# Two norms leave the serial stretch ahead of a recurrence: the keys' norm goes into the input projection, the convolution's group norm into the recurrence's first chunk

## The edit

- The keys' norm: the columns of the projection are taken in the order convolution, `r`, `k`, low-rank (decay, rate, gate), `v`. During the last eight tiles (low-rank and `v`) one tile of `kk` is normed per two tiles: DVE forms `k * k_k` and ACT squares it behind the first, PE sums over a head behind the second, DVE clips and ACT makes the reciprocal root. DVE scales the tile when it begins the next one. All four go through the one buffer `rs`.
- The activations of the low-rank columns run when ACT has copied tile 21, not after the projection.
- The convolution's group norm: its eight sums over groups go behind the first decays and rates of the recurrence, in banks that stand free then; DVE subtracts the means between the first steps of chunk 0; ACT makes squares, logarithm and exponential ahead of chunk 0's first level; DVE scales after the first level, and ACT's Silu comes after the second.
- The recurrence's output is copied, not added, where a chunk writes its columns first, and the memset of `ht[:, 4:8]` is gone.

```diff
+def raw_tile(n):
+    return n - 8 if n < 16 else n - 4 if n < 20 else n - 12
...
-        for h in range(((2,) * 10 + (3, 1))[slot]):
+        for h in range(((2,) * 8 + (3, 1) + (2,) * 2)[slot]):
             yield "product", n, h
+            if n >= 16:
+                yield "key", (n - 16) // 2, n % 2
             n += 1
...
+        conv_tmp = [unit(17, 2)[:, 0:W], unit(19, 2)[:, 0:W], unit(31, 2)[:, 0:W], unit(35, 2)[:, 0:W]]
...  tensor engine
+                    if step == "key":
+                        if h:
+                            pe.wait_ge(kk_sq, w.next(kk_sq))
+                            product("dve", [(Cn("head_sum"), rs)])
+                        continue
...
+            def conv_norm(layer):
+                pe.wait_ge(conv_out, layer + 1)
                 for t in range(4):
-                    product("dve", [(Cn("head_sum"), scr[:, t, :])])
+                    if t >= 2:
+                        pe.wait_ge(conv_centred, 4 * layer + t - 1)
+                    for f, b in parts(layer == 0):
+                        mm = matmul(halves(t % 2)[b], Cn("head_mean"), f(ht[:, t, :]), start=True, stop=True)
+                    mm.then_inc(conv_mean, 1)
+                for t in range(4):
+                    pe.wait_ge(conv_sq, 4 * layer + t + 1)
+                    pe.wait_ge(conv_centred, 4 * layer + min(t + 3, 4))
+                    if t >= 2:
+                        pe.wait_ge(conv_log, 4 * layer + t - 1)
+                    for f, b in parts(layer == 0):
+                        mm = matmul(halves(t % 2)[b], Cn("head_mean"), f(conv_tmp[t]), start=True, stop=True)
+                    mm.then_inc(conv_var, 1)
...
                     else:
                         pe.wait_ge(r_xinit, c0 + i + 1)
+                        pe.wait_ge(conv_log, 4 * (layer + 1))
...
                 decays(0, "rate", (5, 4))
+                conv_norm(layer)
...
                 input_projection(layer)
-                group_norm(0, layer == 0)
-                key_norm()
...  vector engine
+            def scale_key(t):
+                dve.wait_ge(gstd, w.next(gstd))
+                for f, b in parts(True):
+                    ins = tt(f(kk[:, t, :]), f(kk[:, t, :]), f(rs), ALU.mult)
+                ins.then_inc(dve_chain, 1)
+                dve.wait_ge(dve_chain, w.next(dve_chain))
+            def start_key(layer, t):
+                if t:
+                    scale_key(t - 1)
+                ts(kk[:, t, :], rkv[:, 4 + t, :], V(f"k_k{layer}", t), None, ALU.mult).then_inc(kk_raw, 1)
+                dve.wait_ge(kk_raw, w.next(kk_raw))
+            def key_sum(layer, t):
+                j = banks.pair("dve")
+                dve.wait_ge(ready["dve"], banks.n["dve"])
+                for f, b in parts(True):
+                    ins = ts(f(rs), halves(j)[b], 1e-24, None, ALU.max)
+                ins.then_inc(freed["dve"], 1)
+                dve.wait_ge(freed["dve"], banks.n["dve"])
...
-                dve.memset(lo[64:65, 0:2, :], 1.0).then_inc(shifted, 1)
+                        if n == 19:
+                            dve.memset(lo[64:65, 0:2, :], 1.0).then_inc(shifted, 1)
+                scale_key(3)
                 conv_taps(layer, len(CONV_ORDER) - 4, len(CONV_ORDER))
...
+            def centre_conv(layer, t):
+                dve.wait_ge(conv_mean, 4 * layer + t + 1)
+                for f, b in parts(layer == 0):
+                    h = f(ht[:, t, :])
+                    ins = tt(h, h, halves(t % 2)[b], ALU.subtract)
+                ins.then_inc(conv_centred, 1)
+            def scale_conv(layer):
                 for t in range(4):
+                    dve.wait_ge(conv_std, 4 * layer + t + 1)
+                    for f, b in parts(layer == 0):
+                        ins = tt(f(ht[:, t, :]), f(ht[:, t, :]), f(conv_tmp[t]), ALU.mult)
+                    ins.then_inc(conv_scaled, 1)
+                dve.wait_ge(conv_scaled, 4 * layer + 4)
...
-                        ins = tt(y, ps[:, g], y, ALU.add)
+                        first = i < CS // 2 or CS <= i < CS + XS // 2
+                        ins = dve.tensor_copy(y, ps[:, g]) if first else tt(y, ps[:, g], y, ALU.add)
...
                 halves_of_tangents(0)
+                centre_conv(layer, 0)
+                centre_conv(layer, 1)
                 sums_of_decays(0)
+                centre_conv(layer, 2)
+                centre_conv(layer, 3)
                 keys(0)
...
                     level(i, 0)
+                    if i == 0:
+                        scale_conv(layer)
...
-                group_norm(0, layer == 0)
-                key_norm(layer)
                 dve.wait_ge(spilled, 16 * (layer + 1))
-                dve.memset(ht[:, 4:8, :], 0.0)
...  scalar engine
+            def key_norm():
+                banks.pair("dve")
+                act.wait_ge(freed["dve"], banks.n["dve"])
+                for f, b in parts(True):
+                    ins = fn(f(rs), f(rs), ACT.Ln)
+                ins.then_inc(logs, 1)
+                act.wait_ge(logs, w.next(logs))
+                for f, b in parts(True):
+                    ins = fn(f(rs), f(rs), ACT.Exp, scale=-0.5)
+                ins.then_inc(gstd, 1)
...
+                    if step == "key":
+                        if h:
+                            key_norm()
+                        else:
+                            act.wait_ge(kk_raw, w.next(kk_raw))
+                            fn(rs, kk[:, n, :], ACT.Square).then_inc(kk_sq, 1)
...
                         raw_column(layer, n - 8)
+                        if n == 21:
+                            low_rank()
...
+                squares_of_conv(0, 2)
                 powers(0)
+                squares_of_conv(2, 4)
+                deviations_of_conv()
                 for i in range(NCHUNK):
...
                     if i + 1 < NCHUNK:
                         powers(i + 1)
+                    if i == 0:
+                        scaled_conv()
```

More of the change, by code:

```diff
@@ L354, in build @@
         sq_grp = sem("sq_grp")
+        conv_mean = sem("conv_mean")
+        conv_centred = sem("conv_centred")
+        conv_sq = sem("conv_sq")
+        conv_var = sem("conv_var")
+        conv_log = sem("conv_log")
+        conv_std = sem("conv_std")
+        conv_scaled = sem("conv_scaled")
         gstd = sem("gstd")
@@ L776, in input_projection @@
                     a, b, owner = 128 * h, 128 * h + 128, "dve" if n in (2, 3, 6, 7) else "act"
-                    if n >= 20:
-                        a, b = ((0, 64), (64, 128), (128, 256), (0, 32))[n - 20]
+                    if 16 <= n < 20:
+                        a, b = ((0, 64), (64, 128), (128, 256), (0, 32))[n - 16]
                     product(owner, [(wt[:, k, a:b], ht[:, k, :]) for k in range(KT)], rows=b - a,
-                            used=int(h == (1 if n < 20 else 2 if n < 23 else 0)))
+                            used=int(h == (1 if n < 16 or n >= 20 else 2 if n < 19 else 0)))
             def group_norm(base, with_ctx):
-                if base == 0:
-                    pe.wait_ge(conv_out, w.next(conv_out))
                 for t in range(4):
@@ L789, in group_norm @@
                     product("act", [(Cn("head_mean"), scr[:, t, :])], with_ctx)
-            def key_norm():
-                pe.wait_ge(kk_sq, w.next(kk_sq))
+            def conv_norm(layer):
+                pe.wait_ge(conv_out, layer + 1)
                 for t in range(4):
-                    product("dve", [(Cn("head_sum"), scr[:, t, :])])
+                    if t >= 2:
[11 more added lines that the diff above has]
+                    mm.then_inc(conv_var, 1)
             def recurrence(lora, layer):
@@ L1391, in token_shift @@
                 dve.wait_ge(freed["act"], banks.n["act"])
-                rows = 64 if n in (12, 13) else 32 if n == 15 else P
-                dst = (rkv[:, n, :] if n < 12 else lo[:, n - 12, :])[0:rows]
+                m = raw_tile(n + 8)
+                rows = 64 if m in (12, 13) else 32 if m == 15 else P
+                dst = (rkv[:, m, :] if m < 12 else lo[:, m - 12, :])[0:rows]
                 src = tmp[0:rows, n % 2, :]
-                tap = lambda k: V(f"shift_w{layer}", 3 * n + k)[0:rows]
+                tap = lambda k: V(f"shift_w{layer}", 3 * m + k)[0:rows]
                 ts(dst, src[:, 1:1 + W], tap(1), None, ALU.mult).then_inc(dve_chain, 1)
@@ L1405, in _ @@
             gate_read = {}
+            def scale_key(t):
[16 more added lines that the diff above has]
+                dve.wait_ge(freed["dve"], banks.n["dve"])
             def input_projection(layer):
                 for step, n, h in input_steps(layer):
-                    if step != "product":
+                    if step == "key":
+                        (key_sum if h else start_key)(layer, n)
+                    elif step != "product":
                         banks.pair("act")
@@ L1446, in group_norm @@
                 scale_tiles(ht[:, base:base + 4, :], with_ctx)
```

(45 more changed lines are left out.)

## The computation

```python
def conformer_conv(u, conv_w, conv_b, cnorm_g, cnorm_b):
    val, gate = jnp.split(u, 2, axis=-1)
    z = val * jax.nn.sigmoid(gate)
    z = dwconv(z, conv_w) + conv_b
    z = group_norm(z, CONV_GROUPS, cnorm_g, cnorm_b, LN_EPS)
    return jax.nn.silu(z)

def rwkv_prep(u, shift_w, decay_b0, decay_up, iclr_b0, iclr_up, k_k, k_a, g_up):
    u = dwconv(u, shift_w).astype(jnp.float32)
    ...
    r, k, v, w_lo, a_lo, g_lo = jnp.split(u, [RWKV_W, 2 * RWKV_W, o1, o2, o3], axis=-1)
    kk = to_heads(k * k_k)
    kk = kk / jnp.maximum(jnp.sqrt(jnp.sum(kk * kk, axis=-1, keepdims=True)), 1e-12)
    for d in range(2):
        decay = jnp.exp(-DECAY_SCALE * jax.nn.sigmoid(decay_b0[d] + jnp.tanh(w_lo) @ decay_up[d]))
        a = jax.nn.sigmoid(iclr_b0[d] + a_lo @ iclr_up[d])
        ...
    g = jax.nn.sigmoid(g_lo) @ g_up
```

## Baseline

| | |
|---|---|
| median of 3 runs | 4880.35 us (4877.12 to 4880.77) |
| profiled execution, its time | 4877.78 us |
| its span in the profile | 4875.6 us |
| PE busy | 4430.0 us, 91% |
| DVE busy | 2230.8 us, 46% |
| ACT busy | 1275.0 us, 26% |
| chain that ended last | PE 85%, DVE 7%, ACT 4%, DMA 2% |

### Its profile

The page is one execution under the profiler, slowest core; times in us unless marked ns, Lnnn a source line. Parts: engine busy times, 40 slices in busy tenths (PEclk is TensorE's granted clock), DMA queues, the critical chain, the costliest instruction groups (busy, mean ns, idle before and its releaser), DMA issues.

```text
span 4875.6 us, 81457 instructions
## 1 busy us (share of the span) xinstructions
PE 4430.0 (91%) x35773; PEld 3078.7 (63%) x35773; DVE 2230.8 (46%) x2970; ACT 1275.0 (26%) x1599; POOL 113.4 (2%) x107
## 2 busy tenths in 40 slices
PE   5995998989999899699889978998789999999996
PEld 3554997578865454699568536444466666666664
DVE  1475775142200245677343110246256656666663
ACT  2014223010000112322110002145144445444441
POOL 0000000000000000000000000000100000000000
PEclk8997999999999899899999999989889999999998
DMA  5330000111111233000112223200279999999994
GB/s 203 130 130 27 4 4 30 52 44 68 62 43 52 104 130 130 2 4 4 63 69 95 86 76 127 98 1 1 77 288 348 347 349 346 349 352 348 355 345 167
DMA packets 115466, 671.67 MB, mean 138 GB/s; under 512 B 11472, under 2 KB 12496, under 8 KB 57072
## 3 DMA queue, kind: packets, MB, share of 16 engines
q1 hardware_dynamic: 102496, 610.68, 33.0%
q0 software_dynamic: 12672, 56.48, 4.1%
HBM read 637.62 MB, written 30.68 MB: 137 GB/s over the span
## 4 chain that ended last, share of the span: by engine, by line
PE 85%; DVE 7%; ACT 4%; DMA 2%; issue 1%; POOL 0%; SPq 0%; DVEq 0%; ACTq 0%; POOLq 0%
PE psum L705 59%; PE psum L1230 15%; PE psum L1245 9%; DMA ring<-stream 1%; DVE xt L1543 1%; PE psum L1223 1%; ACT ht L2060 1%; PE psum L1119 1%; PE psum L1204 1%; PE psum L1214 1%; DVE work L1832 0%; DVE ht L1352 0%; ACT ht L2046 0%; POOL places L643 0%; DMA sum_rows<-work 0%
## 5 line engine op out<-in xcount | busy, mean ns | idle before, releaser
L705 PE MATMUL psum<-ht,ring 128*128 128x512 f32 (+3 forms) x2368 | 821.0, 507 | 34.1 <-ACT ht L2060 25.9
L705 PE MATMUL psum<-work 64*64 64x64 f32 (+3 forms) x12552 | 679.2, 238 | 60.2 <-DVE work L1531 19.1
L705 PEld LDWEIGHTS psum<-ht,ring 128*128 128x128 f32 (+2 forms) x2368 | 435.7, 185 | 417.2 <-issue 352.7
L705 PEld LDWEIGHTS psum<-work 64*64 64x64 f32 (+2 forms) x12552 | 525.3, 138 | 163.4 <-issue 102.4
L705 PE MATMUL psum<-work,ring 128*128 128x512 f32 (+2 forms) x1488 | 458.0, 469 | 34.8 <-DVE work L1752 24.9
L705 PE MATMUL psum<-work_parts,ahead_parts 128*128 128x512 f32 (+1 forms) x1056 | 378.9, 359 | 32.2 <-DVE ht_parts L1702 32.1
L705 PEld LDWEIGHTS psum<-work,ring 128*128 128x128 f32 (+1 forms) x1488 | 258.7, 197 | 232.6 <-issue 218.5
L705 PE MATMUL psum<-work_parts,ring_parts 128*128 128x512 f32 (+1 forms) x1056 | 378.7, 359 | 0.0
L705 PE MATMUL psum<-ht_parts,ahead_parts 128*128 128x512 f32 (+1 forms) x1056 | 377.0, 357 | 0.0
L1665 DVE SCALAR_TENSOR_TENSOR xt<-psum,mod,xt 128x512 f32<-128x512 f32 x40 | 32.8, 820 | 554.2 <-PE psum L705 554.2
L1230 PE MATMUL psum<-work_parts 128*128 128x512 f32 x1024 | 278.6, 393 | 0.0
(11 more groups left out here) (269 smaller groups left out, 5390.6 us busy)
## 6 DMA issues: line engine op xcount, KB each, us to landing
ring<-stream SPq DMA_DIRECT2D x192, 1024.0 KB, 4.9
ring<-w_in SPq DMA_DIRECT2D x192, 1024.0 KB, 6.8
ht<-w_in SPq DMA_DIRECT2D x64, 1024.0 KB, 4.8
ht<-w_out SPq DMA_DIRECT2D x64, 1024.0 KB, 7.7
ring<-w_out SPq DMA_DIRECT2D x64, 1024.0 KB, 7.2
xt_rows<-xt POOLq DMA_DIRECT2D x2, 3132.0 KB, 11.9
xt<-xt_rows POOLq DMA_DIRECT2D x2, 3132.0 KB, 10.5
xt<-x_cm SPq DMA_DIRECT2D x8, 256.0 KB, 10.1
```

What stands on the lines that cost most here:

```text
L705: mm = pe.matmul(*args, **kwargs)
```

## Forecast, written ahead of the run

TensorE was taken to bound the projection but to wait between it and the recurrence. The terms -47 - 24 + 27 + 14 gave -30 us, about 4850 us; the prediction was 4852 us, range 4834 to 4872.

## On the chip

The edit hardly moved the run time (-0.25%).

The change makes the kernel faster, by less than half of what was forecast: 4869.16 us median (4865.04 to 4872.97) against 4880.77 us (4877.12 to 4884.88), 11 runs each, a ratio of 0.9975 with a 95% interval of 0.9965 to 0.9984. That is 11.6 us where 28 were forecast. The profiled execution took 4869.98 us with a span of 4867.8 us.

The account below looks back on a forecast made before the run.

Parts of the forecast that it names:

- That the serial norms would leave the stretch between projection and recurrence: Between projection and recurrence: of 73.2 us TensorE idle, 14 stay in layer 0 and 12 in layer 1; 47 us saved.
- That the key sums would cost the projection 14 us of waits: In the projection: TensorE's key sums wait for shift, taps, product and square, 3 us three times a layer, about 14 both.
- That the convolution's norm would charge the recurrence 27 us: In chunk 0: delayed factors, waits for ScalarE, scaling and Silu in short handovers; 15 us in layer 0, 12 in layer 1.
- 47 and 24 less 14: Before the recurrence: 47 us idle saved, about 24 us of group-norm sums leaving the stretch, 14 us lost to key-sum waits.
- The way to the other side: In-order VectorE and ScalarE queues stall TensorE 8 to 10 us per key tile, chunk 0 stretches 15 more: 4885 us; slower 0.05.

## Afterwards

### Why the prediction was wrong in size and right in direction

The main cause of the measured 11.6 us (4869.16 against 4880.77): in both layers the recurrence begins earlier, by 24.1 us in layer 0 and 22.2 in layer 1, and its first chunk (64 tokens of each direction) gives back 19.1 and 13.0 us. The gain belongs to the convolution's half: with its norm moved and the keys' norm left in place the kernel took 4869.76 us, 9.7 less than the kernel before beside it (4879.47). With the keys' norm moved alone it took 4876.04, a ratio whose interval holds 1 (0.9984 to 1.0002), and on top of the convolution's half it adds nothing that shows. The forecast gave both halves their full share.

Part of that gain has nothing to do with the norms. The change also drops a memset of the recurrence's output, which stood in VectorE's chain ahead of the first decays for 2.67 us in each layer. In the kernel with the convolution's half alone TensorE's wait at that place is 3.3 us shorter in each layer than before, 9.18 us against 12.45. No run dropped the memset alone, so its share of 5 to 7 us is an estimate from these rows.

**That the serial norms would leave the stretch between projection and recurrence: right.** The forecast was that 73.2 us of TensorE's waits would go and a tail of 26 us stay. Of the waits for the end of the convolution and the two norms nothing is left; the tail (from the last tile to the first decays) has 16.4 us idle in layer 0 and 12.9 in layer 1, 29.3 in all. The miss of 3 us is in the last key's chain. The last tile's seven taps (6.71 us) stand ahead of the key's clip, and then clip, logarithm, exponential and scaling follow in series. ScalarE also loads a table between logarithm and exponential, 1.28 us in the trace; the Trainium skill gives about 1283 ns for a load (ScalarE: Activation LUTs, What ACT_TABLE_LOAD costs), and the trace agrees. The same page says, under its heading on table sets, that logarithm and exponential share one set and need one load; in this trace a load stands ahead of each of the two, so here the measurement decides.

**That the key sums would cost the projection 14 us of waits: the waits were right, and the clock behind them was put at nothing.** TensorE asks for the squared key right behind the next tile, and VectorE has shift, six taps, the scaling of the last key and the product ahead of it. The last tile ended 15.7 us later in layer 0 and 13.6 in layer 1. Of these 29.3 us TensorE stands 12.6, a little under the 14 forecast. The forecast had about 3 us at each of three keys; the trace has one long wait per layer, 4.9 and 4.1 us, and beside it waits of 0.6 to 2.0. The other 16.7 us it is busy longer. With VectorE's taps put behind the key's step the last tile came 11.0 and 9.4 us earlier and was then only 8.8 us later than before, which are the six key sums ahead of it (a row of 1.45 to 1.56 us each). So 7.9 us are neither waits nor sums but the same products at a lower clock: in layer 0 the granted clock up to the last tile was 1.00 before, 0.96 with the change, and 1.00 again with the taps behind. Waits and clock together are the 20.4 us that came back, against 14 forecast.

In the kernel with the taps behind the key's step, 4836.90 us and 32.3 less than the change as made, VectorE is as busy up to layer 0's last tile (95.5 us against 95.1 from 250 us on). That shows that all but the 8.8 us of the sums was lost by the order of VectorE's own queue and not by the key's arithmetic. So the gain of the keys' half was there to have and was spent: the serial chain of the keys' norm that it removed took 19.6 us from its first sum to the first decays in layer 0 and 20.1 in layer 1, and was paid back by a projection longer by 15.7 and 13.6 us and a tail that holds the last key and the last taps one behind the other.

**That the convolution's norm would charge the recurrence 27 us: too small by 5.** Measured were 19.1 us in layer 0 and 13.0 in layer 1. The first factors' products came 6.3 and 3.7 us later after the decays, but then ran faster (4.64 us and not 6.92 and 7.20), which gives 1.7 and 1.9 back. From the first product of the chunk's first level to the next decays layer 0 took 38.3 us and not 23.8, 9.0 of it idle and 5.5 at a lower clock (0.74 and not 1.00); layer 1 took 11.1 us more. There ScalarE's table load (1.28 us) and eight Silus (4.89) stand ahead of a copy that the next product waits 5.87 us for, and VectorE's scaling (two groups of 1.96 us) stands ahead of a merge that TensorE waits 4.03 us for. With the Silu alone put behind the last chunk the kernel took 4854.33 us, 14.8 less than the change as made: 6.0 and 6.1 us of it in the first chunks, and nothing came back, as ScalarE had been idle for 6.64 us at that place. So 12.1 of the 32.1 us are shown by a run; the share of VectorE's scaling and of the later factors is read from the trace only. The forecast named both operations but gave them no price of their own, and none to the clock.

**The sum.** The forecast had 57 us for the earlier beginning (47 and 24 less 14) and 27 back, 30 in all; the traces show 46.3 and 32.1, which is 14.2. The miss of 10.7 us at the beginning is 6.4 in the projection (20.4 for 14), 3.3 in the tail, and 1 left over; the miss in the first chunks is 5.1. A third loss stood in no term of the forecast. Behind layer 1's recurrence the same 1608 TensorE instructions, with the same waits, are busy 496.9 us and not 491.6, and the stretch takes 5.5 us more. In every kernel with the convolution's norm in the first chunk it took 3.2 to 5.8 us more than before, with the keys' norm moved alone 0.1. Why the clock differs there stays open.

What was left untried: both repairs in one kernel, so whether their 32.3 and 14.8 us add up is open; VectorE's scaling at another place; and the dropped memset alone.

**The way to the other side** that the forecast named, stalls of 8 to 10 us at each key tile and a first chunk stretched by 15 more, is what happened in a smaller size: the longest stall at a key was 4.9 us. With 20.4 us of waits and clock in the projections and 32.1 in the chunks it ate most of the gain, not all.

### What to carry to other kernels

When a serial step is moved beside a busy one, follow it through each engine's queue. It costs the work that stands ahead of it there. Here six or seven taps stood ahead of each key's step, and putting them behind it took 32 us off with VectorE as busy as before. A result that nobody wants for 300 us (here the Silu) belongs in a hole that the profile shows, not at the first place where its input is ready; price it by the copy behind it in the queue. Price small things that leave a serial stretch as well: here one memset of 2.67 us a layer was an estimated 5 of 11.6 us. And test the halves of a double change alone: here one half carried the whole gain.

### What the runs showed of the hardware

Short waits cost more than their length. In the kernel before, the 641 instructions of the first chunk ran at a granted clock of 1.00. With the change, and waits of 2.5 to 5.9 us in and ahead of them, it is 0.74: 64 small products take 3.68 us at a granted clock of 0.50 (1.2 GHz) against 2.08 at 1.00 (2.4 GHz). In layer 1 a wait of 4.1 us in the projection was followed by two tiles in 23.93 us at 0.87, where the two tiles ahead of it took 20.91 at 1.00:

```profile
1876.74 20.91 PE L721 MATMUL psum<-ht,ring 128*128 128x512 f32 x64
...
1908.89 23.93 PE L721 MATMUL psum<-ht,ring 128*128 128x512 f32 x64 [4.09 <-DVE rs L1461]
```

The Trainium skill describes this as a gate with two states, the slow one the default, that activity releases (TensorE: Matmul & The Clock Gate, Part 1). This case shows the two levels, with 3.68 us at the lower and 2.08 at the upper for the same 64 products.

The waits alone do not fix the clock. Behind layer 1's recurrence both kernels have the same wait of 9.8 us for the group norm, and the eight products that follow it took 5.15 us in the kernel before and 6.35 in the kernel after.
